# Making both halves of expert chunk G+2 ahead of SiLU and product of chunk G, from the second expert on

## The chip, the cores and the metric

The kernel runs on one core of a Trainium2 chip. The metric is the device time of that core in microseconds. Before the change it is 1394.48 us, the median of three runs (1392.77 to 1395.32).

## What is computed

A two-layer decoder trunk over 512 tokens of width 1024. Each layer has a mixer (recurrence, latent attention, sparse attention) and then a channel mixer; in the second layer that is a mixture of 8 experts, of which every token takes its best two:

```python
def swiglu(x, wg, wu, wd):
    return (jax.nn.silu(x @ wg) * (x @ wu)) @ wd

for e in range(N_EXPERTS):                      # 8
    y = y + gate[..., e:e + 1] * swiglu(x, wg[e], wu[e], wd[e])   # wg, wu: 1024 x 1408, wd: 1408 x 1024
```

Everything is float32. The change lies in the stage of the experts alone, from about 918 to 1368 us of a span of 1392.5 us.

## The kernel before

**Products in two halves.** TensorE multiplies 16-bit numbers here. Every float32 weight w is written as a high half (float16 of 256 w) and a low half (float16 of what is left), and every product takes three matmuls: high by high, high by low, low by high (`product`, lines 1117 to 1119). ScalarE makes the high half (`expert_hi`, line 785), VectorE the low half out of the float32 weights and the high half (`expert_remainder`, line 928).

**Tiling.** An expert's inner width of 1408 is cut into FC = 11 chunks of 128. A chunk G (G = 0 to 87, eleven per expert; n is the expert's place, f the chunk within it) has 128 x 3072 float32 weights: gate, up and down. The experts are taken in an order by load. Their token slots, `CAPS`, are 184, 112, 168, 112, 144, 128, 144, 128 for n = 0 to 7. Experts 1, 3, 5 and 7 are called narrow here, 2, 4 and 6 wide.

**Rings.** The float32 weights arrive in a ring of 4 places (`ES`), the halves lie in rings of 4 (`EP`). SyncE issues the load of chunk G+4 once the low half of chunk G is made (line 1047), because that empties the place. The high half of chunk G+2 goes where that of chunk G-2 was, so line 784 waits until TensorE has finished the down product of chunk G-2 (`down_mm`).

**Order on TensorE**, one pass of the loop per G: `up_stream(G)`, gate and up, 48 matmuls, which waits for the low half of G; `down_stream(G-1)`, which waits for the product of chunk G-1 (24 matmuls in the experts with more than 128 slots, 6 of 512 columns in the others, lines 671 to 683); then, in some chunks, two extras. A slot turn (`turn_rows`, line 638) transposes the next expert's tokens, in chunks f = 2, 4, 6, 8 of experts 1 to 6: 8 transposes where the next expert is wide, 4 where it is narrow. A result turn (`turn`, line 689) transposes the results of the expert before, in chunks f = 2 to 5 of the narrow experts.

**Order on ScalarE**, one pass per G: SiLU of the gate product of chunk G (line 810, waits for `up_mm`); the high half of chunk G+2; at f = 0 the copies of the results of the expert before (line 815, four of them, or line 822, two of them), which wait for `down_stream(G-1)`; then the copy of the slot turn (line 805) and of the result turn (line 819) of this pass, each of which waits for TensorE's turn.

**Order on VectorE**, one pass per G: `split_product(G)`, three instructions (lines 956, 959 and 961: SiLU times up, its bfloat16 half, what is left), after which `down_stream(G)` may run; then the low half of chunk G+2.

An engine takes its instructions in the order in which they are written, and waits at the head of its queue. The order above is written out by hand in `experts_pe`, `experts_act` and `experts_dve`; nothing plans it.

Of the kernel before, what the change touches and what calls it, by code (L numbers as in the profile page):

```python
# [29 lines left out]
P = 128  # L30
# [19 lines left out]
FE = 1408  # L50
# [14 lines left out]
NG = NE * FC  # L65
ES, EP = 4, 4
LEAD = 2
NEG = -1.0e30
SCALE_MLA = float(DQK) ** -0.5
SCALE_NSA = float(HD) ** -0.5  # L70
# [74 lines left out]
def trunk(nc, io, known):  # L145
    with ExitStack() as ctx:
# [634 lines left out]
        def expert_hi(act, G):  # L781
            act.wait_ge(*expert_load(G))
            if G >= EP:
                act.wait_ge(M["down_mm"], FC + G - EP + 1)
            act.activation(ew_hi_[:, G % EP, :], ew[:, G % ES, :], ACT.Copy, scale=SW).then_inc(M["hi_ready"], 1)  # L785
# [8 lines left out]
        def experts_act(act):  # L794
# [47 lines left out]
                first_hi(p)  # L842
            for G in range(NG):
                n, f = divmod(G, FC)
                act.wait_ge(M["up_mm"], G + 1)
                if G >= 2:
                    act.wait_ge(M["product"], FC + G - 1)
                silu(G % 2, bank[G % 2], CAPS[n])
                if G < NG - LEAD:
                    expert_hi(act, G + LEAD)  # L850
                if G == LEAD:
                    act.wait_ge(*ready("lg_sub"))
                    act.activation(lg, lg, ACT.Exp).then_inc(*signal("lg_exp"))
                if f == 0 and n >= 1:
                    act.wait_ge(M["down_mm"], FC + G)
                    if by_rows(n - 1):
                        act.wait_ge(M["turned"], TURNED[n - 1])
                        act.wait_ge(M["stored"], STORED[n - 1])
                        for half in range(2):
                            rows(half, CAPS[n - 1], 1)  # L860
                    else:
                        for j in range(4):
                            result(j, CAPS[n - 1])
                j = f - gather_from(n)
                if 0 <= j < KC and n == 0:
                    gathered(n + 1, j, bank[6], (n + 1) % 2, CAPS[n + 1])
                j = slot_step(n, f)
                if j is not None:
                    rows_turned(n + 1, j)
                if n >= 1 and not by_rows(n - 1) and 2 <= f < 2 + len(turns(CAPS[n - 1])):  # L870
                    j = f - 2
                    if j == 0 and n >= 2:
                        act.wait_ge(M["stored"], STORED[n - 1])
                    act.wait_ge(M["turned_mm"], TURNS[n - 1] + j + 1)
                    turned(j, bank[7], CAPS[n - 1], 1)
# [11 lines left out]
            with act.If(over > 0):  # L887
                act.wait_ge(M["down_mm"], FC + NG)
                act.wait_ge(M["stored_last"], STORED[NE] - STORED[NE - 1])
                with act.Fori(1, ROUNDS) as r:  # L890
                    with act.Fori(0, NE) as e:
# [8 lines left out]
                        for j in range(KC):  # L900
                            gathered(n, j, bank[6], 0, CAP)
                        for f in range(LEAD + 1):
                            hi_again(f)
                        for f in range(FC):
                            act.wait_ge(M["up_mm"], n * FC + f + 1)
                            act.wait_ge(M["product"], n * FC + FC + last_in(2, f) + 1)
                            silu(f % 2, bank[f % 2], CAP)
                            if 0 < f < FC - LEAD:
                                hi_again(f + LEAD)
                        act.wait_ge(M["down_mm"], n * FC + 2 * FC)  # L910
# [15 lines left out]
        def expert_remainder(dve, G):  # L926
            dve.wait_ge(M["hi_ready"], G + 1)
            dve.scalar_tensor_tensor(out=ew_lo_[:, G % EP, :], in0=ew[:, G % ES, :], scalar=SW,  # L928
                                     in1=ew_hi_[:, G % EP, :], op0=ALU.mult,
                                     op1=ALU.subtract).then_inc(M["lo_ready"], 1)  # L930

        def experts_dve(dve, places):

            def one_hot(n, e, r):
                dve.wait_ge(M["gather_mm"], n * KC)
                for i in range(TT):
                    dve.tensor_scalar(hot[:, i, 0:CAP], iota[:, bass.ds(r * CAP - CAP, CAP)],
                                      posm_[:, bass.ds(i * NE + e, 1)], None, ALU.is_equal).then_inc(M["hot"], 1)

            def one_hot_rank(n):  # L940
                for i in range(TT):
                    dve.tensor_scalar(hot[:, i, 0:CAPS[n]], iota[:, 0:CAPS[n]], posm[:, i, n:n + 1], None,
                                      ALU.is_equal).then_inc(M["hot"], 1)

            def first_lo(p):
                dve.wait_ge(M["first_hi"], p + 1)
                G, part, _ = first_part(p)
                dve.scalar_tensor_tensor(out=ew_lo_[:, G, part], in0=ew[:, G, part], scalar=SW, in1=ew_hi_[:, G, part],
                                         op0=ALU.mult, op1=ALU.subtract).then_inc(M["first_lo"], 1)
                if p in (2, 4):  # L950
                    dve.wait_ge(M["first_lo"], p + 1)
                    dve.sem_inc(M["lo_ready"], 1)

            def split_product(b, two, three, cap, n_product, n_split):

                dve.scalar_tensor_tensor(out=eaf[:, two, 0:cap], in0=b[:, cap:2 * cap], scalar=1.0 / SW,
                                         in1=esg[:, two, 0:cap], op0=ALU.mult, op1=ALU.mult).then_inc(M["product"], 1)
                dve.wait_ge(M["product"], n_product)
                dve.tensor_copy(eact_h[:, three, 0:cap], eaf[:, two, 0:cap]).then_inc(M["split"], 1)
                dve.wait_ge(M["split"], n_split)  # L960
                dve.tensor_tensor(eact_l[:, three, 0:cap], eaf[:, two, 0:cap], eact_h[:, three, 0:cap],
                                  ALU.subtract).then_inc(M["act_ready"], 1)

            one_hot_rank(0)
            for i in range(TT):
                token_lower(dve, i)
            for p in range(4):
                first_lo(p)
            for G in range(NG):
                n, f = divmod(G, FC)  # L970
                dve.wait_ge(M["silu"], G + 1)
                if G >= 2:
                    dve.wait_ge(M["act_ready"], G - 1)
                split_product(bank[G % 2], G % 2, G % 3, CAPS[n], FC + G + 1, G + 1)
                if G == 0:
                    first_lo(4)
                if G < NG - LEAD:
                    expert_remainder(dve, G + LEAD)
                if G == 0:
                    dve.wait_ge(M["gather_mm"], KC)  # L980
                    one_hot_rank(1)
                if G == 2 * LEAD:
                    places()
            dve.wait_ge(M["down_mm"], FC + NG)
            dve.wait_ge(M["stored"], STORED[NE - 1])
            dve.tensor_scalar(ystage[0:CAPS[NE - 1], 0, T:], bank[3][0:CAPS[NE - 1], :], 1.0 / (SW * SX), None,
                              ALU.mult).then_inc(M["turned_last"], 1)
            dve.sem_inc(M["hot"], (NE - 2) * TT)
            over = dve.value_load(flag[0:1, 0:1])
            with dve.If(over > 0):  # L990
                shifted = dve.tensor_tensor(posm, posm, caps.unsqueeze(1).broadcast_to([P, TT, NE]), ALU.subtract)
                shifted.then_inc(*signal("posm_shifted"))
                dve.wait_ge(*ready("posm_shifted"))
                with dve.Fori(1, ROUNDS) as r:
                    with dve.Fori(0, NE) as e:
                        n = r * NE + e

                        def remainder_again(f):
                            dve.wait_ge(M["hi_ready"], n * FC + f + 1)
                            dve.scalar_tensor_tensor(out=ew_lo_[:, f % EP, :], in0=ew[:, f % ES, :], scalar=SW,  # L1000
                                                     in1=ew_hi_[:, f % EP, :], op0=ALU.mult,
                                                     op1=ALU.subtract).then_inc(M["lo_ready"], 1)

                        one_hot(n, e, r)
                        for f in range(LEAD + 1):
                            remainder_again(f)
                        for f in range(FC):
                            dve.wait_ge(M["silu"], n * FC + f + 1)
                            if f >= 2:
                                dve.wait_ge(M["act_ready"], n * FC + f - 1)  # L1010
                            split_product(bank[f % 2], f % 2, f % 3, CAP, n * FC + FC + f + 1, n * FC + f + 1)
                            if 0 < f < FC - LEAD:
                                remainder_again(f + LEAD)
# [1621 lines left out]
```

## Time and profile before

| | |
|---|---|
| median of three runs | 1394.48 us |
| the profiled execution | 1394.32 us |
| its span, from first to last instruction | 1392.5 us |
| TensorE busy | 1318.3 us (95%) |
| VectorE busy | 995.9 us (72%) |
| ScalarE busy | 680.9 us (49%) |
| mean granted TensorE clock | 0.991 |

Busy times are sums over the whole span. A matmul's end in the profile is modelled, and neighbouring matmuls overlap (0.21 us long, 0.05 us apart), so TensorE's real idle time is read from the distance between the starts of neighbouring matmuls.

### The profile page before, as it was taken

Reading aid. Unit: us, or ns where it says so; the run is one execution under the profiler, and the core shown is the slowest. Engines: PE = TensorE matmul, PEld = TensorE weight load, DVE = VectorE, ACT = ScalarE, POOL = GpSimd, SP = SyncE. Lnnn points to the kernel's source line nnn. Section 1 sums busy time; section 2 is a strip of 40 time slices with the busy share of each in tenths; the row PEclk is TensorE's granted clock in tenths of the full one; section 3 lists DMA queues with packets and bytes.
Section 4 is the critical chain, followed back from the end, with each engine's and each line's share of the span. In section 5 each row is a group of like instructions: output and inputs, shape, how many; then the busy total and the mean of one; then the engine's idle time right before and its main releaser. Section 6 shows DMA issues by size and latency. Waiting matters only on the chain.

```text
span 1392.5 us, 25141 instructions
## 1 busy us (share of the span) xinstructions
PE 1318.3 (95%) x10385; PEld 818.8 (59%) x10385; DVE 995.9 (72%) x1611; ACT 680.9 (49%) x1018; POOL 131.5 (9%) x113
## 2 busy tenths in 40 slices
PE   7999899999999999999999899989999999999992
PEld 4357444444444444444356444569979988978971
DVE  6986797685640456334986886678788888888886
ACT  6245675353210232112245764365576676676672
POOL 0010420410000000030001000501200000000003
PEclk9999999999999999999999999999999999999996
DMA  9330784334220343015220000158999999999975
GB/s 320 106 91 16 257 294 136 136 136 167 106 91 0 136 170 132 0 31 212 71 84 24 16 1 16 61 200 334 360 375 360 322 337 378 357 330 367 343 272 198
DMA packets 39999, 255.70 MB, mean 184 GB/s; under 512 B 5626, under 2 KB 6650, under 8 KB 25418
## 3 DMA queue, kind: packets, MB, share of 16 engines
q1 hardware_dynamic: 30490, 220.20, 42.7%
q0 software_dynamic: 8960, 33.26, 7.2%
q8 instruction: 85, 1.39, 0.4%
q10 hardware_dynamic: 432, 0.59, 0.1%
q14 instruction: 32, 0.26, 0.1%
HBM read 218.28 MB, written 33.65 MB: 181 GB/s over the span
## 4 chain that ended last, share of the span: by engine, by line
PE 75%; DVE 14%; ACT 6%; issue 2%; DMA 2%; SPq 0%; POOL 0%; ACTq 0%; DVEq 0%
PE bank L1117 19%; PE bank L1119 18%; PE bank L1118 18%; DVE arena L928 6%; ACT arena L785 5%; PE bank L1338 3%; PE bank L1384 2%; PE bank L1354 2%; DVE bank L2108 2%; DVE arena L2131 2%; PE bank L1245 1%; PE bank L1182 1%; PE bank L1244 1%; PE bank L1232 1%; ACT arena L1654 1%
## 5 line engine op out<-in xcount | busy, mean ns | idle before, releaser
L928 DVE SCALAR_TENSOR_TENSOR arena<-arena 128x3072 f16<-128x3072 f32 x86 | 288.8, 3358 | 57.1 <-ACT arena L785 56.4
L785 ACT ACTIVATE arena<-arena 128x3072 f16<-128x3072 f32 x86 | 237.0, 2756 | 0.1
L1117 PE MATMUL bank<-arena 128*128 128x144 bf16 (+3 forms) x894 | 219.4, 264 | 11.5 <-DVE arena L928 5.1
L1119 PE MATMUL bank<-arena 128*128 128x144 bf16 (+3 forms) x894 | 219.2, 264 | 0.0
L1118 PE MATMUL bank<-arena 128*128 128x144 f16 (+3 forms) x894 | 219.2, 264 | 0.0
L1117 PE MATMUL bank<-hh,wring_hi 128*128 128x512 bf16 x352 | 133.9, 381 | 0.0
L1119 PE MATMUL bank<-hh,wring_lo 128*128 128x512 bf16 x352 | 133.7, 380 | 0.0
L1118 PE MATMUL bank<-hl,wring_hi 128*128 128x512 f16 x352 | 133.7, 380 | 0.0
L1119 PE MATMUL bank<-hh,arena 128*128 128x512 bf16 x338 | 128.1, 379 | 0.0
L1118 PE MATMUL bank<-hl,arena 128*128 128x512 f16 x338 | 128.1, 379 | 0.0
L1117 PE MATMUL bank<-hh,arena 128*128 128x512 bf16 x338 | 128.1, 379 | 0.0
L1117 PE MATMUL bank<-wring_hi,arena 128*128 128x112 bf16 (+1 forms) x704 | 113.7, 216 | 6.9 <-DVE arena L928 6.5
L1118 PE MATMUL bank<-wring_lo,arena 128*128 128x112 f16 (+1 forms) x704 | 113.4, 216 | 0.0
L1119 PE MATMUL bank<-wring_hi,arena 128*128 128x112 bf16 (+1 forms) x704 | 113.4, 216 | 0.0
L1117 PEld LDWEIGHTS bank<-arena 128*128 128x128 f16 x894 | 87.4, 98 | 39.3 <-DVE arena L928 7.5
L1457 ACT ACTIVATE wring_hi<-wstage 128x1024 f16<-128x1024 f32 x44 | 46.3, 1054 | 130.2 <-PE bank L1119 124.4
L1654 ACT ACTIVATE arena<-bank,small 128x128 f32<-128x128 f32 (+3 forms) x144 | 74.9, 525 | 57.3 <-DVE small L2108 52.1
L1118 PEld LDWEIGHTS bank<-arena 128*128 128x128 f16 x894 | 87.5, 98 | 22.6 <-issue 0.3
L1119 PEld LDWEIGHTS bank<-arena 128*128 128x128 f16 x894 | 87.5, 98 | 22.4
L810 ACT ACTIVATE hf<-bank 128x144 f32<-128x144 f32 (+4 forms) x88 | 25.2, 287 | 144.4 <-PE bank L1119 141.4
L2108 DVE CUSTOM_DVE_ANT_0 bank<-bank,causal 128x128 f32<-128x128 f32 (+3 forms) x144 | 69.0, 512 | 21.6 <-PE bank L1338 20.6
L1473 ACT ACTIVATE arena<-arena 128x512 f32<-128x512 f32 x22 | 13.8, 629 | 135.2 <-DVE arena L1829 135.2
(336 smaller groups left out, 2669.8 us busy)
## 6 DMA issues: line engine op xcount, KB each, us to landing
arena<-in_ew SPq DMA_DIRECT2D x86, 1536.0 KB, 9.0
arena<-in_dw SPq DMA_DIRECT2D x22, 1536.0 KB, 6.7
wstage<-in_w_chunk SPq DMA_DIRECT2D x44, 512.0 KB, 3.6
expert_results<-iota POOLq DMA_DIRECT2D x9, 2048.0 KB
arena<-in_cmp_w SPq DMA_DIRECT2D x2, 2048.0 KB, 9.8
expert_slots<-iota POOLq DMA_DIRECT2D x5, 512.0 KB
expert_results<-wstage SPq DMA_DIRECT2D x5, 512.0 KB
arena<-in_w_tok SPq DMA_DIRECT2D x2, 1096.0 KB, 7.1
```

Of the source, the lines that this page charges most:

```text
L785: act.activation(ew_hi_[:, G % EP, :], ew[:, G % ES, :], ACT.Copy, scale=SW).then_inc(M["hi_ready"], 1)
L928: dve.scalar_tensor_tensor(out=ew_lo_[:, G % EP, :], in0=ew[:, G % ES, :], scalar=SW, in1=ew_hi_[:, G % EP, :], op0=ALU.mult, op1=ALU.subt ...
L1117: pe.matmul(out, w_hi, x_hi, start=first, stop=False)
L1118: pe.matmul(out, w_hi, x_lo, start=False, stop=False)
L1119: return pe.matmul(out, w_lo, x_hi, start=False, stop=last)
L1338: pe.matmul(score_bank[n % 4][:, 0:N], q, k, start=True, stop=True).then_inc(*signal("s_mm", l, n))
L1354: mm = pe.transpose(turn_bank[n % 2][:, at * P:(at + 1) * P], Pt[u % 2][:, ab, OFF[i] + kb * P:OFF[i] + (kb + 1) * P], ident[:, :])
L1384: mm = pe.matmul(ob[ab * HD:(ab + 1) * HD, kb * P:T], v, turned_row(u % 2, ab, kb), start=(kb == 0 and kind == "mla"), stop=(closes and kb ...
L1457: act.activation(wring_hi[:, J % WR, :, :], wstage[:, J % WS, :, :], ACT.Copy, scale=SW).then_inc(*signal("w_hi", J))
L1654: act.activation(Pt[u % 2][:, ab, OFF[i]:OFF[i] + N], score_bank[n % 4][:, 0:N], ACT.Exp, bias=nmx[:, n % 8:n % 8 + 1], scale=-1.0, accum_ ...
L2108: dve.tensor_tensor_reduce(block, block, causal[:, T - (i + 1) * P:], -1.0, 3.0e38, ALU.add, ALU.min, nmx[:, m:m + 1]).then_inc(*signal("n ...
L2131: dve.tensor_scalar(v, v, rsum[:, u % 2, at:at + 1], None, ALU.mult).then_inc(*signal("pn", l, n))
```

## The change

One constant is added, `FIRST_TURN` = 1408 / 128 = 11, the first chunk of the second expert. For G below 11 the order stays. From G = 11 on, ScalarE makes the high half of chunk G+2 before it waits for chunk G's gate and up product and runs its SiLU, and VectorE makes the low half of chunk G+2 before `split_product(G)`. No instruction is added or taken away; the order of SyncE and of TensorE is not touched. The loop that repeats experts when a load does not fit keeps its order.

```diff
--- before.py
+++ after.py
@@ -65,6 +65,7 @@
 NG = NE * FC
 ES, EP = 4, 4
 LEAD = 2
+FIRST_TURN = FE // P
 NEG = -1.0e30
 SCALE_MLA = float(DQK) ** -0.5
 SCALE_NSA = float(HD) ** -0.5
@@ -842,11 +843,13 @@
                 first_hi(p)
             for G in range(NG):
                 n, f = divmod(G, FC)
+                if FIRST_TURN <= G < NG - LEAD:
+                    expert_hi(act, G + LEAD)
                 act.wait_ge(M["up_mm"], G + 1)
                 if G >= 2:
                     act.wait_ge(M["product"], FC + G - 1)
                 silu(G % 2, bank[G % 2], CAPS[n])
-                if G < NG - LEAD:
+                if G < FIRST_TURN:
                     expert_hi(act, G + LEAD)
                 if G == LEAD:
                     act.wait_ge(*ready("lg_sub"))
@@ -968,13 +971,15 @@
                 first_lo(p)
             for G in range(NG):
                 n, f = divmod(G, FC)
+                if FIRST_TURN <= G < NG - LEAD:
+                    expert_remainder(dve, G + LEAD)
                 dve.wait_ge(M["silu"], G + 1)
                 if G >= 2:
                     dve.wait_ge(M["act_ready"], G - 1)
                 split_product(bank[G % 2], G % 2, G % 3, CAPS[n], FC + G + 1, G + 1)
                 if G == 0:
                     first_lo(4)
-                if G < NG - LEAD:
+                if G < FIRST_TURN:
                     expert_remainder(dve, G + LEAD)
                 if G == 0:
                     dve.wait_ge(M["gather_mm"], KC)
```

## Rows read from the trace of the kernel before

**Rows 1.** Stretches, one per expert: length, busy PE, PEld, DVE, ACT, POOL; PEclk, DMA, GB/s.

```profile
999.98:1056.26 56.28, 54.04 (x717) 44.86 (x715) 49.17 (x49) 41.81 (x38) 0.00 (x0) 1.00 0.96 362
1056.26:1108.25 51.99, 51.99 (x739) 51.85 (x737) 41.16 (x41) 31.31 (x24) 0.00 (x0) 1.00 0.91 338
1108.25:1163.47 55.22, 52.76 (x718) 43.66 (x716) 48.60 (x49) 41.36 (x38) 0.00 (x0) 1.00 0.94 363
1163.47:1211.62 48.15, 46.61 (x740) 45.53 (x738) 41.35 (x41) 31.33 (x25) 0.00 (x0) 1.00 0.93 348
1211.62:1269.00 57.38, 55.55 (x718) 44.75 (x716) 48.85 (x49) 41.32 (x38) 0.00 (x0) 1.00 0.95 354
...
1317.15:1364.41 47.26, 44.05 (x580) 34.85 (x577) 39.37 (x40) 29.70 (x27) 6.59 (x4) 1.00 0.75 265
```

**Rows 2.** Groups of instructions, 932 to 1364 us: busy, mean ns, idle before, releasers.

```profile
L928 DVE SCALAR_TENSOR_TENSOR arena<-arena 128x3072 f16<-128x3072 f32 x86 | 288.8, 3358 | 57.1 <-ACT arena L785 56.4 <-DVE arena L948 0.2
L785 ACT ACTIVATE arena<-arena 128x3072 f16<-128x3072 f32 x86 | 237.0, 2756 | 0.1
```

**Rows 3.** Timeline of ScalarE in expert 3: start, length, what.

```profile
1149.57 0.26 ACT L810 ACTIVATE hf<-bank 128x112 f32<-128x112 f32 x1 [1.40 <-PE bank L1119]
1149.73 2.76 ACT L785 ACTIVATE arena<-arena 128x3072 f16<-128x3072 f32 x1
1153.66 0.26 ACT L810 ACTIVATE hf<-bank 128x112 f32<-128x112 f32 x1 [1.18 <-PE bank L1119]
```

**Rows 4.** Timeline of VectorE in the same stretch.

```profile
1147.68 3.36 DVE L928 SCALAR_TENSOR_TENSOR arena<-arena 128x3072 f16<-128x3072 f32 x1
1150.96 0.27 DVE L956 SCALAR_TENSOR_TENSOR hf<-bank,hf 128x112 f32<-128x112 f32 x1
...
1152.52 3.36 DVE L928 SCALAR_TENSOR_TENSOR arena<-arena 128x3072 f16<-128x3072 f32 x1 [0.74 <-ACT arena L785]
```

**Rows 5.** Timeline of TensorE in the same stretch.

```profile
1149.37 0.38 PE L681 MATMUL bank<-arena 128*112 128x512 f16 x1
...
1151.10 0.22 PE L1117 MATMUL bank<-wring_hi,arena 128*128 128x112 bf16 x1 [0.26 <-DVE arena L928]
```

**Rows 6.** Timeline of TensorE, a chunk with slot turn and result turn.

```profile
1118.29 1.15 PE L638 MATMUL bank<-identb,hh 128*128 128x128 bf16 x8
1119.37 0.66 PE L689 MATMUL bank<-ident,arena 128*128 128x128 f32 x4
```

**Rows 7.** Timeline of TensorE in a wide expert: down product and slot turn.

```profile
1168.58 0.23 PE L671 MATMUL bank<-arena 128*128 128x144 bf16 x1
...
1170.08 0.39 PE L638 MATMUL bank<-identb,hl 128*128 128x128 bf16 x4
```

**Rows 8.** Timeline of ScalarE at the start of expert 3 and beside the turns of rows 6.

```profile
1111.07 1.46 ACT L815 ACTIVATE arena<-bank 128x336 f32<-128x336 f32 x4
...
1120.00 0.63 ACT L805 COPY arena<-bank 128x576 bf16<-128x576 bf16 x1
1120.52 0.60 ACT L819 COPY wstage<-bank 128x512 f32<-128x512 f32 x1
```

**Rows 9.** Timeline of TensorE at the last chunk.

```profile
1365.66 0.39 PE L681 MATMUL bank<-arena 128*128 128x512 f16 x1 [0.91 <-DVE arena L961]
...
1366.75 0.38 PE L683 MATMUL bank<-arena 128*128 128x512 f16 x1
```

**Rows 10.** Timeline of VectorE at the last chunk.

```profile
1364.72 0.29 DVE L956 SCALAR_TENSOR_TENSOR hf<-bank,hf 128x128 f32<-128x128 f32 x1 [3.39 <-ACT hf L810]
```

**Rows 11.** Timeline of ScalarE at the last chunk.

```profile
1364.41 0.28 ACT L810 ACTIVATE hf<-bank 128x128 f32<-128x128 f32 x1 [5.07 <-PE bank L1119]
1367.21 0.60 ACT L822 ACTIVATE wstage<-bank 128x512 f32<-128x512 f32 x1 [2.52 <-PE bank L683]
```

**Rows 12.** Transfers of 924 to 932 us, before the weights' ring is full.

```profile
DMA packets 443, 3.44 MB, mean 430 GB/s; under 512 B 51, under 2 KB 51, under 8 KB 156
```

**Rows 13.** Transfers of 1200 to 1300 us, issues with median us to landing.

```profile
arena<-in_ew SPq DMA_DIRECT2D x20, 1536.0 KB, 8.6
```

## The prediction

> **What bounds the kernel now.** I read the page's parts 1 and 2 first: TensorE is busy nearly everywhere, and the change touches only the stage of the experts. Then the stretches of that stage, one per expert [rows 1]; look at the length and the busy PE. Expert 2 (51.99 us) has no idle TensorE. The others miss 2.24, 2.46, 1.54, 1.83 and 3.21 us, and expert 6 repeats expert 4 (48.15 us, 1.54 missing): 12.8 us in all. Since modelled ends hide a little of each pause, I take 13 to 19 us as all that can be won. Then the groups [rows 2]: VectorE stands idle for 57.1 us before its low halves, 56.4 of them for ScalarE's high half, while ScalarE idles 0.1 us before its own: a high half has never waited for a load. Last the timelines of one plain pair of chunks in a narrow expert [rows 3 to 5]. What the reader is to see is a loop of two chunks:
>
> - SiLU of G starts (1149.57), the high half of G+2 0.16 later (1149.73);
> - its low half starts 2.79 after that (1152.52);
> - a low half releases the up product 3.42 after its start (1147.68 to 1151.10);
> - SiLU starts 0.20 after the up product's end (1149.37 to 1149.57), which therefore lasts 1153.66 - 0.20 - 1151.10 = 2.36.
>
> Sum 0.16 + 2.79 + 3.42 + 2.36 + 0.20 = 8.93 us for two chunks. TensorE's own work for them is two up products of 2.36 and two down products of 1.30 (six matmuls, the sixth starts 1.09 after the first [rows 9]), 7.32, with 8.4 where a slot turn of 1.08 [rows 6] is in. So a plain pair is bound by the halves and loses 0.5 to 1.6 us.
>
> **What the change removes.** The high half no longer waits for SiLU, thus not for the up product of G. The loop above is gone, and in experts of 144 slots or more the halves are then ready in time.
>
> **What it puts in its place.** The high half of G+3 now stands behind everything that ScalarE does in the pass of G, and `down_stream(G+1)` stands behind the low half of G+3, as `split_product(G+1)` follows it on VectorE. New loop, from the start of `down_stream(G-1)`, plain and narrow: its last matmul starts at 1.09, ScalarE can start 0.46 after that (1366.75 to 1367.21 [rows 9, 11]), at 1.55 (that wait, `down_mm`, is the ring's); low half 2.79 later, 4.34; split 3.28 after the low half's start [rows 4], 7.62; down product 0.94 after that (1364.72 to 1365.66 [rows 9, 10]; 0.88 at 112 slots by its shorter instructions), 8.5. That is better than 8.93.
>
> But where the pass holds copies, ScalarE waits in it for TensorE's turns, which come after `down_stream(G-1)` in the same pass. Before, the high half ran ahead of these copies and hid their wait; now it comes behind them.
>
> - Slot turn alone: the turn starts at 1.30 and ends at 2.45 (1.15 [rows 6]), the copy starts 0.08 later, the next instruction 0.52 after it (1120.00 to 1120.52 [rows 8]): high half at 3.05, low half 5.84, split 9.12, down product 10.0.
> - Slot turn and result turn: the second ends at 1.30 + 1.08 + 0.66 = 3.04 [rows 6]; its copy of 0.60 [rows 8] lets go at about 3.6: high half 3.6, low half 6.4, split 9.7, down product 10.55. TensorE's own work for the pair is 9.33.
> - Result turn alone: high half at about 2.5, down product 9.45.
> - First chunk of a narrow expert: four copies of results, 1.46 us [rows 8], behind the down product of a wide chunk (end 1.74 at 168 slots): high half at 3.35, down product at 10.3, where the old loop of 8.93 ran.
>
> What is queued behind a waiting copy: high half, SiLU of G+1; and behind the late low half on VectorE the split, for which TensorE waits with everything. Each such copy is thus on the path once per two chunks.
>
> **The sum, expert by expert,** over six pairs (narrow) or five (wide), against rows 1.
>
> - Expert 1 (56.28): 10.55 for the first pair (results of a 184-slot expert), 2 x 10.6, 2 x 10.1, and 9.56 for the last, where TensorE's work rules (1.30 + 3.48 + 1.30 + 3.48, with up products of 168 columns). 61.5, so +5.1.
> - Expert 2: TensorE's pair is 10.6, the new loop with its small turn 9.7. Nothing.
> - Expert 3 (55.22): 10.3 + 2 x 10.5 + 2 x 9.95 + 8.6 = 59.8, +4.6.
> - Expert 4 (48.15): a pair cost 9.6, the old loop with an up product of 144 columns, 3.0. Now: down product 1.50 until the turn (1168.58 to 1170.08 [rows 7]), turn of 0.39, copy at 1.95, 0.48 for it, then 2.79 + 3.28 + 0.96 = 9.43, above TensorE's 9.22. Four pairs gain 0.17, the ends 0.35: -1.05. Expert 6 the same.
> - Expert 5 (57.38): 9.95 + 2 x 10.6 + 2 x 10.0 + 8.6 = 59.7, +2.3.
> - Expert 7 (47.26) has no slot turn: +0.65 at its start, +0.2 for the pairs with result turns, and -1.5 for the rest, where its plain pairs fall from 9.27 (8.93 and the longer up product of 128 columns) to 8.52 and the last two chunks make no halves: -0.6. I keep here that the last SiLU starts at 1364.41 [rows 11], 0.9 later than its up product's place in the queue would give.
>
> Together 5.1 + 4.6 + 2.3 - 1.05 - 1.05 - 0.6 = +9.3 us. The profiled execution took 1394.32 us (span 1392.5), 0.16 below the median; 1394.3 + 9.3 = 1403.6, rounded down to **1403 us** for the signal times that I may have taken too long.
>
> **Costs without a row.** No copy waits for a turn in the trace of before, so the latency of 0.08 is from another pair of engines' rows; between 0 and 0.3 for the 16 passes with copies in narrow experts, -1 to +4 us. The pauses of TensorE grow to 1 to 2.5 us; its granted clock is 1.00 in all stretches of rows 1, and I keep it; a fall to the lower of the two levels in a stretch would double up products there, so only the upper end of the range knows it. Loads: they are issued when a low half is done, so they move with it. From there to the high half that needs them is four chunks less 2.79 + 3.36, at five us a chunk 13.9 us, against a median of 8.6 to landing [rows 13]. At the old pace of 4.46 it is 11.7. They are hidden by the slower pace; if late, SiLU would now wait for a load too, as it did not before.
>
> **A rule beside this.** ScalarE's order is what my loop hangs on. By the Trainium skill, "PSUM — Partial Sum Buffer", Engine vs sequencer instructions, the queues of ScalarE and VectorE are strictly first in, first out; by that rule the copy that waits holds back the high half, and the trace agrees as far as it goes (1120.00, 1120.52 in the written order). Without it the sum would be that of the first rival.
>
> **Rivals.**
>
> 1. *The copies are off the path* and only the plain loop counts: the turns end soon enough, or the wait for `down_mm` comes later than they do anyway. A pair then costs the greater of 8.5 and TensorE's work. Experts 1, 3, 5: about -2.1 each; 4 and 6: -2.2 each; 7: -3.9; together -14.7, 1379.6 us. For it: 56.4 us of waits for the high half vanish. Against it: the slot turn ends 2.45 after the down product's start, 0.9 later than `down_mm` lets the high half go. It decides wherever the turn and its copy take less than about 0.4 us, which in narrow experts they don't. Faster than before.
> 2. *The transfers bound the stage*, and new order or old cost the same: 1394 us. For it: a DMA share of 0.91 to 0.96 [rows 1]. Against it: that share is as high at 5.2 us a chunk (51.99 / 10) as at 4.6 (55.22 / 12), and 430 GB/s were moved at the start of the stage [rows 12]. By the Trainium skill, "DMA: Bandwidth & Descriptors", Where 436 GB/s comes from, about 358 GB/s of HBM bind such loads; this trace differs, with 362 and 363 over whole experts and 430 in a stretch, and the measurement decides. By that figure rival 1 would win only about 8 us (an estimate from it).
> 3. *Loads come late as well.* SiLU of G is queued behind the high half of G+2 and so behind its load. At the starts of experts, where slots and results share the rings, each late us is a us on the path; four or five places of 1 to 2 us, 1410 us. Against it the margin of five us above.
>
> **How the numbers follow.** My forecast 0.70, its own range 1398 to 1408 (the latency, and 0.3 us on each of some 16 pairs). Rival 1 0.13, rival 2 0.08, rival 3 0.09. The range of 1393 to 1410 leaves out rival 1 and little else. A change under 0.2% (2.8 us) can't be told from none here. Faster 0.13, same 0.09, slower 0.78.
>
> **What would show it.** Right: in narrow experts each slot copy (line 805) ahead of a high half with idle ScalarE before it, released by TensorE's turn; the down product, not the up product, waiting, for line 961; pairs of 10 to 10.6 us in chunks with turns, 8.5 without; stretches of 61.5, 52.0, 59.8, 47.1, 59.7, 47.1 and 46.7 us. The waits of line 928 for line 785 are fewer in plain chunks. Wrong: narrow stretches shorter than in rows 1 would mean rival 1; high halves with idle time released by a load, rival 3.

## The result and the profile after

The changed kernel takes 1402.93 us, the median of five runs (1402.86 to 1409.01), against 1393.35 us for five runs of the kernel before (1392.77 to 1395.32; the three ahead and two more): a ratio of 1.0071 with a 95% interval of 1.0057 to 1.0084. It is slower by 0.7%, as forecast (1403 us). The profiled execution took 1402.88 us, its span 1401.1 us, 8.6 longer than before.

The stretches of the kernel after, one per expert from the second, with the columns of [rows 1]. A narrow one holds 12 chunks and a wide one 10, as there. Each is cut 0.20 us behind the start of the down product that follows the up product of its first chunk. Before, SiLU started just there; now SiLU can stand behind a high half (that of chunk 11 starts at 1000.13 and not at 998.87), so these cuts follow TensorE. The last stretch ends at the last SiLU, before and after.

```profile
998.87:1060.75 61.88, 54.68 (x717) 45.45 (x715) 50.35 (x49) 43.11 (x39) 0.00 (x0) 1.00 0.95 359
1060.75:1112.63 51.88, 51.88 (x739) 51.88 (x737) 41.83 (x40) 32.16 (x25) 0.00 (x0) 1.00 0.89 328
1112.63:1172.85 60.22, 53.01 (x717) 44.25 (x715) 48.16 (x48) 41.34 (x39) 0.00 (x0) 1.00 0.89 329
1172.85:1220.32 47.47, 46.46 (x740) 45.53 (x738) 40.75 (x40) 32.53 (x25) 0.00 (x0) 1.00 0.94 354
1220.32:1280.18 59.86, 55.75 (x718) 45.06 (x716) 48.71 (x48) 40.99 (x39) 0.00 (x0) 1.00 0.90 337
...
1327.65:1373.42 45.77, 42.91 (x575) 35.15 (x573) 37.44 (x39) 27.14 (x28) 6.36 (x4) 1.00 0.74 260
sum 374.55, PE 351.15 PEld 312.85 DVE 308.00 ACT 249.79 POOL 6.36; mean PE 50.16 PEld 44.69 DVE 44.00 ACT 35.68 POOL 0.91
```

Expert 1 took 61.88 us (56.28 before), expert 3 took 60.22 (55.22), expert 5 took 59.86 (57.38): the three with wide neighbours and a slot turn of 8 transposes lose 13.1 us. Expert 2 is unchanged, experts 4 and 6 win 0.7 each, expert 7 wins 1.5. The granted clock is 1.00 in all of them.

Who waited for whom in the stage of the experts, 932 to 1375 us of the kernel after (waiting engine, its tile and line; who released it; us, times, longest):

```profile
DVE arena L931 <- ACT arena L786: 68.5, 56, 2.5
...
ACT hf L811 <- PE bank L1124: 38.8, 32, 4.4
ACT arena L806 <- PE bank L639: 32.0, 12, 3.5
PEld bank L682 <- DVE arena L964: 25.9, 27, 1.7
ACT arena L786 <- PE bank L674: 21.8, 18, 1.6
PE bank L682 <- DVE arena L964: 21.1, 25, 1.5
ACT arena L786 <- PE bank L684: 12.9, 14, 2.5
ACT wstage L820 <- PE bank L690: 11.4, 10, 2.8
ACT wring_hi L806 <- PE bank L639: 11.3, 6, 2.2
ACT wring_lo L806 <- PE bank L639: 10.5, 6, 1.8
```

and the same of the kernel before:

```profile
ACT hf L810 <- PE bank L1119: 141.4, 85, 5.1
...
DVE arena L928 <- ACT arena L785: 56.4, 66, 1.7
PEld bank L1117 <- DVE arena L928: 22.2, 33, 1.7
PE bank L1117 <- DVE arena L928: 11.6, 30, 1.4
```

Line numbers have moved: after, 786 is the high half (785 before), 931 the low half (928), 806 and 820 the copies of slot and result turns (805, 819), 811 SiLU (810), 964 the last instruction of the split (961), 682 the row-form down product (681), 1122 the first matmul of a product (1117). Before, TensorE waited for the low half at its up products (22.2 us by the weight loads). After, 3.1 us of that are left, and TensorE waits at its down products for the split (25.9 us by the weight loads, 21.1 by the matmuls). VectorE waits for the high half less often than before, 56 times for 66, but longer in total, 68.5 for 56.4 us, and ScalarE now waits for the turns: 32.0, 11.4, 11.3 and 10.5 us, where none of these copies had waited.

One pair of chunks of expert 3 shows the new loop. ScalarE in the kernel after (start us, length, what, idle before and its releaser):

```profile
1152.88 0.24 ACT L811 ACTIVATE hf<-bank 128x112 f32<-128x112 f32 x1
1156.51 0.64 ACT L806 COPY arena<-bank 128x576 f16<-128x576 f16 x1 [3.39 <-PE bank L639]
1157.05 2.77 ACT L786 ACTIVATE arena<-arena 128x3072 f16<-128x3072 f32 x1
1159.71 0.26 ACT L811 ACTIVATE hf<-bank 128x112 f32<-128x112 f32 x1
```

VectorE there:

```profile
1153.05 0.27 DVE L959 SCALAR_TENSOR_TENSOR hf<-bank,hf 128x112 f32<-128x112 f32 x1
...
1153.80 3.35 DVE L931 SCALAR_TENSOR_TENSOR arena<-arena 128x3072 f16<-128x3072 f32 x1
...
1159.85 3.36 DVE L931 SCALAR_TENSOR_TENSOR arena<-arena 128x3072 f16<-128x3072 f32 x1 [1.95 <-ACT arena L786]
```

TensorE there, row-form down product, slot turn and next pair's down product:

```profile
1153.93 0.42 PE L682 MATMUL bank<-arena 128*112 128x512 f16 x1 [1.47 <-DVE arena L964]
...
1155.27 1.15 PE L639 MATMUL bank<-identh,hh 128*128 128x128 f16 x8
...
1164.01 0.42 PE L682 MATMUL bank<-arena 128*112 128x512 f16 x1 [1.47 <-DVE arena L964]
```

The down product starts at 1153.93, the slot turn 1.34 later, and ends about 1156.42. The copy for which ScalarE has stood idle 3.39 us starts at 1156.51; behind it comes the high half (1157.05), the low half (1159.85, after 1.95 us of idle VectorE), and, one split later, the down product two chunks on at 1164.01: 10.08 us for the pair. The forecast said 10.0 for it. From the down product's start to the high half it is 3.12 us here (1157.05 - 1153.93; 3.05 forecast), where 1.55 would do without the copy and its wait.

### The profile page after: what moved, and what is told of

Read it like the earlier page. It is cut to its first block, busy times and chain, and to the rows that moved or that the text cites. A ratio compares the mean times of both kernels' runs of the same rounds, so it can differ in the third digit from the quotient of the medians.

```text
span 1401.1 us, 25141 instructions
## 1 busy us (share of the span) xinstructions
PE 1316.7 (94%) x10385; PEld 820.2 (59%) x10385; DVE 994.1 (71%) x1611; ACT 684.1 (49%) x1018; POOL 131.4 (9%) x113
## 4 chain that ended last, share of the span: by engine, by line
PE 70%; DVE 11%; issue 9%; ACT 8%; DMA 2%; SPq 0%; POOL 0%; ACTq 0%; DVEq 0%
PE bank L1122 16%; PE bank L1123 16%; PE bank L1124 16%; ACT arena L786 6%; PE bank L1343 3%; PE bank L1389 2%; PE bank L1359 2%; DVE bank L2113 2%; DVE arena L2136 2%; PE bank L672 1%; PE bank L674 1%; PE bank L673 1%; PE bank L682 1%; PE bank L639 1%; PE bank L1250 1%
## 5 line engine op out<-in xcount | busy, mean ns | idle before, releaser
L931 DVE SCALAR_TENSOR_TENSOR arena<-arena 128x3072 f16<-128x3072 f32 x86 | 288.6, 3357 | 68.8 <-ACT arena L786 68.5
L1659 ACT ACTIVATE arena<-bank,small 128x128 f32<-128x128 f32 (+3 forms) x144 | 75.0, 525 | 57.1 <-DVE small L2113 51.9
L672 PE MATMUL bank<-arena 128*128 128x144 bf16 (+2 forms) x352 | 74.3, 233 | 3.9 <-DVE arena L964 3.0
```

Of the source, the lines that this page charges most:

```text
L672: pe.matmul(out, hi, a_hi, start=(first and m % 2 == 0), stop=False, skip_group_check=True)
L1659: act.activation(Pt[u % 2][:, ab, OFF[i]:OFF[i] + N], score_bank[n % 4][:, 0:N], ACT.Exp, bias=nmx[:, n % 8:n % 8 + 1], scale=-1.0, accum_ ...
```

## The experiments

Each kernel was timed beside the kernel before on the same chip. The first four experiments ran on one chip, the last three on another. The kernel before took 1393.35 us beside the changed kernel, 1393.05 beside the first four and 1394.89 beside the last three, so a distance between kernels of different groups is good to 1 or 2 us only. Theory A is that of the prediction: the loss is the loop down product, turn, copy, high half, low half, split, down product, and it takes the new order on both engines. Theory B is rival 2 (transfers set the pace). Theory C says that the copies don't matter. Theory D says that they lie beside the loop.

### Only ScalarE in the new order

```diff
@@ experts_dve, against the changed kernel
-                if FIRST_TURN <= G < NG - LEAD:
-                    expert_remainder(dve, G + LEAD)
                 dve.wait_ge(M["silu"], G + 1)
...
-                if G < FIRST_TURN:
+                if G < NG - LEAD:
                     expert_remainder(dve, G + LEAD)
```

> ScalarE keeps the new order (high half of G+2 ahead of SiLU of G), VectorE goes back to the old one (split of G, then the low half of G+2). Theory A (the loss is the loop down product, turn, copy, high half, low half, split, down product): this needs both orders, since with the split ahead of the low half the down product no longer stands behind the low half. The late high half then has three chunks until its up product (about 11.7 us against 12.6 or more), so TensorE's own work is left, at least 8.2 us a plain pair by VectorE. By the pairs: experts 1 to 7 take 53.3, 51.9, 52.2, 46.6, 54.8, 46.6 and some 43 us, 15 us less than before: 1378 us. Theory B (transfers set the pace of the narrow experts): no faster than before, 1392 to 1396 us, with high halves waiting for loads. Theory C (the copies don't matter, VectorE's order alone costs): 1378 to 1393 us, so this run tells B from A and C.

Measured: 1377.96 us (1376.69 to 1382.31), ratio to before 0.9899 (0.9878 to 0.992). That is 15 us faster than before and 25 us faster than the changed kernel, of which it is a part. Stretches of this kernel, cut in the same way, the last one too (it ends at 1346.28; the last SiLU starts at 1347.36):

```profile
999.24:1053.87 54.63, 53.70 (x717) 44.97 (x715) 50.20 (x49) 42.44 (x39) 0.00 (x0) 1.00 0.97 369
...
1105.75:1158.05 52.30, 51.93 (x718) 43.94 (x716) 46.90 (x49) 40.64 (x39) 0.00 (x0) 1.00 0.95 368
1158.05:1204.06 46.01, 45.74 (x740) 45.56 (x738) 42.35 (x41) 32.75 (x25) 0.00 (x0) 1.00 0.98 377
1204.06:1258.76 54.70, 54.70 (x718) 45.07 (x716) 48.43 (x49) 40.85 (x39) 0.00 (x0) 1.00 0.96 367
...
1304.33:1346.28 41.95, 41.94 (x575) 34.96 (x573) 37.39 (x40) 27.03 (x27) 5.46 (x3) 1.00 0.73 271
sum 347.04, PE 345.46 PEld 311.94 DVE 308.06 ACT 248.91 POOL 5.46; mean PE 49.35 PEld 44.56 DVE 44.01 ACT 35.56 POOL 0.78
```

TensorE is busy for 345.46 of 347.04 us: almost nothing of the pauses of [rows 1] is left. The stretches are as expected within 1.3 us. Expert 1 is the furthest above (54.6 for 53.3); one high half near its end waited 2.24 us for a load. Expert 7 is at 43.0 as expected, if it is counted to its last SiLU as in [rows 1]. A plain narrow pair took 8.41 to 8.45 us, for 8.93 before. Groups of this kernel, 932 to 1360 us (busy, mean ns | idle before, releasers):

```profile
L931 DVE SCALAR_TENSOR_TENSOR arena<-arena 128x3072 f16<-128x3072 f32 x86 | 288.3, 3352 | 10.8 <-ACT arena L786 9.1 <-issue 1.6 <-DVE arena L951 0.2
L786 ACT ACTIVATE arena<-arena 128x3072 f16<-128x3072 f32 x86 | 237.7, 2765 | 40.1 <-DMA arena<-in_ew 20.3 <-PE bank L674 17.3 <-PE bank L684 2.4
```

The high half still waits, 40.1 us in all, 20.3 of them for loads (0.1 us in [rows 2]), but the low half idles for only 10.8 us and TensorE hardly at all. Theory B falls: the kernel is faster, and five of the seven stretches ran at 367 to 377 GB/s, above the 338 to 363 of the first six in [rows 1]. By the Trainium skill, "DMA: Bandwidth & Descriptors", Where 436 GB/s comes from, loads from HBM are bound by about 358, half of what two cores share. Here one core is at work; its 367 to 377 are above that figure, and the measurement decides. Theory A holds in its sharpest point, that the early high half by itself is a gain, as long as the split isn't behind the low half.

### Only VectorE in the new order

```diff
@@ experts_act, against the changed kernel
-                if FIRST_TURN <= G < NG - LEAD:
-                    expert_hi(act, G + LEAD)
                 act.wait_ge(M["up_mm"], G + 1)
...
-                if G < FIRST_TURN:
+                if G < NG - LEAD:
                     expert_hi(act, G + LEAD)
```

> VectorE keeps the new order (low half of G+2 ahead of split of G), ScalarE goes back to the old one (SiLU of G, then the high half of G+2). Theory A: every down product of G now stands behind SiLU, high half, low half and split in one row. Pair of chunks: down 1.30, up 2.36, 0.20, 0.16, high half 2.79, low half 3.28, split 0.88 = 11.0 us in narrow experts (8.93 to 9.37 before), 11.9 at 144 slots (9.6), 12.5 at 168 slots (10.64): some 37 pairs times 2.1, about +75 us: 1470 us (1450 to 1480). Theory C in the form that VectorE's order alone made the +9.6 us: 1403 us.

Measured: 1538.51 us (1532.68 to 1543.21), ratio 1.103 (1.1003 to 1.1058). The direction and the loop are as expected, the size is not: +145 us, not +75. The loop of a wide pair in expert 4 reads: SiLU 1239.85, high half 1240.04, low half 1242.82, split 1246.10, down product 1247.07, up product 1249.69, SiLU 1253.42, 13.57 us where 11.9 was expected. Five matmuls of that down product and of the up product behind it, from TensorE's timeline of this kernel:

```profile
1247.07 0.24 PE L672 MATMUL bank<-arena 128*128 128x144 bf16 x1 [2.54 <-DVE arena L962]
...
1247.53 0.32 PE L672 MATMUL bank<-arena 128*128 128x144 bf16 x1
1247.65 0.32 PE L673 MATMUL bank<-arena 128*128 128x144 f16 x1
...
1249.69 0.32 PE L1120 MATMUL bank<-arena 128*128 128x144 bf16 x1
1249.81 0.32 PE L1121 MATMUL bank<-arena 128*128 128x144 f16 x1
```

and stretches of it (columns as in [rows 1], the clock ahead of the DMA share):

```profile
1239.65:1247.07 7.42, 4.88 (x79) 4.70 (x77) 4.12 (x4) 5.92 (x5) 0.00 (x0) 1.00 0.44 174
1247.07:1248.30 1.23, 1.23 (x13) 1.23 (x14) 0.75 (x1) 0.44 (x1) 0.00 (x0) 0.62 0.99 170
1248.30:1249.70 1.40, 1.40 (x15) 1.40 (x13) 1.40 (x1) 0.00 (x0) 0.00 (x0) 0.50 0.78 316
```

The first matmuls after 2.54 us of idle time start 0.06 to 0.07 apart, those from 1247.53 on 0.12 apart, and the granted clock of 1248.30 to 1249.70 is 0.50: TensorE had fallen to the lower of its two levels, 1.2 GHz, shortly after it took work up again. The down product took 2.62 us for 1.50 and the up product 3.53 (1249.69 to the next down product at 1253.22) for 3.0: with 1.12 and 0.53 taken off, the pair is 11.9, as expected. By the Trainium skill, "TensorE: Matmul & The Clock Gate", What's actually happening, a gate halves TensorE's clock when it has been little used; the trace agrees with the two levels. In narrow experts the expectation also forgot the slot turn, which lies in this loop: the pair from chunk 16 took 15.9 us, 11.0 and 1.1 for the turn and 3.8 for the clock (2.60 + 1.49 + 4.46 us for down product, turn and up product, instead of 1.30 + 1.08 + 2.36). Over 1000 to 1425 us the mean clock was 0.88, and over 1000 to 1513 us too. So of the 70 us beyond the expectation up to some 60 are the clock (an estimate, 0.12 of 513 us), and some 13 the forgotten slot turns (12 times 1.1).

### Copies behind the next high half

```diff
@@ experts_act, against the changed kernel
+            behind = []
             for G in range(NG):
                 if FIRST_TURN <= G < NG - LEAD:
                     expert_hi(act, G + LEAD)
+                for copy in behind:
+                    copy()
+                behind.clear()
                 act.wait_ge(M["up_mm"], G + 1)
...
-                    rows_turned(n + 1, j)
+                    behind.append(lambda n=n, j=j: rows_turned(n + 1, j))
```

(for results and result turns in the same way)

> The changed kernel, but from chunk 11 on every copy of a pass (results, slot turn, result turn) is made in the next pass, behind its high half and ahead of its SiLU. Theory A: the high half waits for the down product of G-1 alone, so all pairs cost the greater of 8.5 and TensorE's work: experts 1 to 7 at about 54.2, 51.9, 53.0, 46.0, 55.3, 46.0, 45 us, in all some 14 to 23 us under the changed kernel: 1380 to 1385 us. Theory B: 1393 us or more. Theory C: 1403 us, nothing changes.

Measured: 1390.48 us (1389.35 to 1392.8, ten runs), ratio to before 0.9983 (0.9973 to 0.9992): 12.4 us under the changed kernel. The loop is what theory A says: the pairs with slot turns fell to 9.34, 9.32, 8.51 and 9.22 us, which is TensorE's own work or the plain loop of 8.5. Theory C falls. The gain is under the expected 14 to 23, and the time above the expected 1380 to 1385. Its trace shows two things that take from the gain. At the first chunk of an expert the results are now copied behind the high half, and `down_stream` waits for them:

```profile
1003.20 2.77 ACT L787 ACTIVATE arena<-arena 128x3072 f16<-128x3072 f32 x1 [0.44 <-PE bank L675]
1005.87 1.56 ACT L817 ACTIVATE arena<-bank 128x368 f32<-128x368 f32 x4
```

```profile
1007.58 0.39 PE L683 MATMUL bank<-arena 128*112 128x512 f16 x1 [1.64 <-ACT arena L817]
```

(ScalarE and TensorE of this kernel; line 787 is the high half, 817 the results, 683 the down product.) The first pairs of the narrow experts took 10.4, 9.9, 9.9 and 9.9 us, little or no better than in the changed kernel (10.5, 10.3, 9.9 and 9.9), where the expectation had them at TensorE's own work or 8.5. And the high half waited for loads for 5.8 us (3.0 in the changed kernel), 2.25 of them in the last pair of expert 1 (11.5 us for 9.6).

### Only the slot copies behind

The same edit for `rows_turned` alone.

> As before, but only the copy of the slot turn is moved behind the next high half; results and result turns stay where they are. Theory A: the six pairs of narrow experts with a slot turn alone fall from 10.1 or 10.2 to 8.5 (9 us in all), those with both turns stay at 10.6, as the result turn ends after the slot turn; in experts 4 and 6 pairs fall from 9.52 to 9.2 (2 us in all): 1392 us. Theory C: 1403 us.

Measured: 1394.65 us (1392.17 to 1398.68, ten runs), ratio 1.0013 (1.0002 to 1.0024), 8.3 us under the changed kernel, where 11 was expected. Pair by pair it is as expected: 8.55 and 8.81 for the pairs with a slot turn alone in expert 1 (10.20 each in the changed kernel), 9.22 in experts 4 and 6 (9.52), and 10.6 where a result turn is left. The experts' stage of the profiled run was 9.8 us shorter than in the changed kernel. The rest, 1 to 3 us, lies within the spread of its runs and is not settled.

### A longer slot copy, in the changed kernel

```diff
@@ rows_turned
+                act.wait_ge(M["gathered"], n * KC + j * (KC // SLOT_STEPS))
+                act.copy(causal[:, 0:T], bank[6][:, 0:T])
                 act.copy((xg_h, xg_l)[part][n % 2][:, k0 * cap:(k0 + SLOT_CHUNKS) * cap],
```

(the added wait is for the copy before, long done; nothing reads `causal` any more)

> The changed kernel; each copy of a slot turn gets a copy of 128x512 float32 ahead of it on ScalarE that nothing reads (0.48 us until the next instruction starts). Theory A: the copy lies in the loop of two chunks, so each of the 12 pairs with a slot turn in experts 1, 3 and 5 and of the 8 in experts 4 and 6 costs 0.48 more (10.2 becomes 10.7, 9.52 becomes 10.0), expert 2 nothing: +9.6 us on the changed kernel, 1412 us. Theory D (the loss is only the wait for the down product and the copies are beside it): 1403 us.

Measured: 1412.67 us (1411.63 to 1414.08), ratio 1.0126 (1.0101 to 1.015). That is 9.7 us above the changed kernel, where +9.6 was expected. But the kernel before was slower as well beside this run: counted from it, this kernel is at +17.8 us and the changed one at +9.6, which leaves +8.2. ScalarE in that kernel, with the longer copy between the wait for the turn and the high half:

```profile
1156.70 0.25 ACT L813 ACTIVATE hf<-bank 128x112 f32<-128x112 f32 x1
1161.49 0.58 ACT L807 COPY causal<-bank 128x512 f32<-128x512 f32 x1 [4.54 <-PE bank L639]
1161.97 0.65 ACT L808 COPY arena<-bank 128x576 f16<-128x576 f16 x1
1162.50 2.78 ACT L786 ACTIVATE arena<-arena 128x3072 f16<-128x3072 f32 x1
```

From the turn's release to the high half it is 1.01 us (1161.49 to 1162.50) for 0.54 in the changed kernel. Pairs went from 10.20 to 10.63, from 9.52 to 9.95, from 10.61 to 11.00: by about 0.43 and not 0.48, or 8.6 us for 20 pairs. Two overlapping pairs grew by more, from chunk 39 on from 10.08 to 13.37 and from chunk 40 on from 10.08 to 11.32. TensorE's clock had fallen there, as its timeline and a stretch show:

```profile
1158.19 0.42 PE L682 MATMUL bank<-arena 128*112 128x512 f16 x1 [1.90 <-DVE arena L966]
...
1159.57 0.63 PE L684 MATMUL bank<-arena 128*112 128x512 f16 x1
```

```profile
1159.20:1160.00 0.80, 0.80 (x4) 0.32 (x2) 0.80 (x1) 0.00 (x0) 0.00 (x0) 0.50 1.03 425
```

After 1.90 us of idle time the down product started at full speed, and about 1 us later the granted clock was 0.50. It was back at 1.00 at about 1166. The fall is part of why ScalarE stood idle for 4.54 us above, for 3.39 in the changed kernel. The fall made expert 3 some 1.3 us longer than the copies alone (it grew by 3.0 us, experts 1 and 5 by 1.7 each). So the +9.7 for +9.6 is in part luck, and the copies' own price is some 8 to 9 us. Theory D falls: the copy's time is on the path, once per two chunks.

### A longer slot copy, with only ScalarE in the new order

> The same longer copy in the kernel in which only ScalarE has the new order. Theory A: there the late high half has slack until its up product, so nothing or under 2 us changes: 1378 to 1380 us. If the copies are a cost by themselves: 1388 us.

Measured: 1379.19 us (1378.4 to 1383.38), ratio 0.9895 (0.9866 to 0.9925), 1.2 us over the kernel without the longer copy, on another chip, and within the spread; the ratios are the same (0.9895 and 0.9899). Pairs in the middle of experts are the same (8.41, 9.22, 9.04); two overlapping pairs early in expert 1 went from 9.48 to 10.68 and from 9.44 to 10.65, where a high half waited 3.46 us for its load (2.26 without the longer copy). So the very copy that costs some 8 to 9 us with both orders is free, within 1 to 2 us, with one of them. This is what tells the interplay from a cost of ScalarE's order alone.

### Only ScalarE, from chunk 2 on

`FIRST_TURN = LEAD`, with VectorE in its old order.

> Only ScalarE has the new order, but from chunk 2 on and not from chunk 11. TensorE is already at work without pauses in most of expert 0 (pairs of chunks at 184 slots), so 0 to 2 us better than from chunk 11: 1376 to 1378 us. If loads, which are late at the start of the stage, now hold back SiLU: 1378 to 1382 us.

Measured: 1377.97 us (1375.94 to 1379.04), ratio 0.9878 (0.9852 to 0.9904), the same as from chunk 11 on (1377.96). Against the kernel before beside each it is 16.9 us for 15.1, and the intervals overlap: nothing tells the two apart. They are the fastest kernels of this study, 1.0 to 1.2% under the kernel before.

## Why the prediction was right

- **What bounded the kernel.** Right. The loop SiLU, high half, low half, up product was the bound in plain pairs: with ScalarE's order alone changed, 15 us of the 13 to 19 were won, and a plain narrow pair fell from 8.93 to 8.41.
- **The new loop.** Right, and close to the pair: slot turn alone 10.0 forecast, 10.08 to 10.20 measured; both turns 10.55, 10.55 to 10.69; result turns alone 9.45, 9.42 and 9.48; plain 8.5, 8.40 and 8.57; first pair of expert 3 10.3, 10.26. The longer copy showed it: 0.43 us more in each pair with a slot turn.
- **By expert.** 61.5, 52.0, 59.8, 47.1, 59.7, 47.1, 46.7 forecast; 61.9, 51.9, 60.2, 47.5, 59.9, 47.5, 45.8 measured. The wide experts won 0.7 and not 1.05: their pair took 9.52 for 9.43 (the terms given for it, 1.95 + 0.48 + 2.79 + 3.28 + 0.96, add up to 9.46), and the first pair 9.94.
- **Where a term was off.** In expert 7 the forecast kept the last SiLU's 0.9 us behind its up product [rows 11]. After, the last SiLU starts at 1373.42, at the usual 0.20 behind it, and the 0.9 us are gone. What held that SiLU back before is not shown. The 0.9 us were made up by the wide experts and by 0.4 us more in experts 1 and 3. The stage grew by 10.1 us (374.55 for 364.43); the span by 8.6, since the stage began 1.1 us sooner (998.87 for 999.98) and what follows it took 0.4 less. The first of these two has nothing to do with the change, so the match of 1402.9 and 1403 is in part luck of about a microsecond.
- **The waits' latency** was taken as 0.08 from another row; it is 0.09 (the turn's end at 1156.42 to the copy at 1156.51).
- **The clock.** Idle times of up to 1.5 us before a down product left it, in the changed kernel, at 1.00, as assumed. The margin is small: with the longer copy it fell once, behind 1.90 us of idle time.
- **Loads.** High halves waited for a load for 3.0 us in the whole stage, once, without an effect on the pair (10.53). Rival 3 had its mechanism and no price that shows.
- **What wasn't seen.** Rival 1 was put as "the copies are off the path", and given 0.13. The prediction did not work out that the two halves of the change could be taken apart, and that ScalarE's half is the whole gain: rival 1's 1379.6 us is nearly what that half alone brings (1378), by another mechanism: there the split is ahead of the low half, and the copies are still ahead of the high half.

## What to carry to other kernels

When an instruction is moved ahead in one queue, list what it now stands behind from the pass before: a short copy that waits for another engine was free as long as something long ran ahead of it. In this kernel, to make things early on one engine (ScalarE) gave slack, to do so on the second in line (VectorE) spent it, since the product of the present chunk then waits for the making of a later one. Try the halves of such a change one at a time.

## What the runs showed of the hardware

The changed kernel's TensorE, idle for up to 1.5 us before the down products of its narrow pairs, kept a granted clock of 1.00; with only VectorE's order changed and mostly 2.5 to 3.5 us idle before a down product, it fell to 0.50 again and again (mean 0.88 over 513 us), which cost up to some 60 of the 145 us (an estimate from that mean). In between, with the longer copy in the changed kernel, it fell once, to 0.50 from about 1159 to 1166 us, behind 1.90 us of idle time, while twice 1.98 us in expert 1 of the same run (before the down products at 1043.34 and 1053.98) left it at 1.00. So the length of one pause does not decide it, and no limit is read from this.

One core moved 367 to 377 GB/s over whole experts of 46 to 55 us.
